# Attention with unsplit softmax weights and packed score rows

## The chip, the cores and the metric

The kernel runs on one core of one Trainium2 chip. The metric is the device time of one execution in microseconds (us), lower is better; the kernel before has a median of 3676.67 us over three runs (3674.7 to 3681.83).

## The reference

One layer of a hybrid backbone for two groups of tokens, 2048 sampled ones and 256 of a prompt, model width 1024. The part that the change touches is the attention of eight heads. A head's query has 64 plain and 32 rotary numbers, its keys likewise; values are 64 wide. The sampled tokens see 256 cached and their own 2048 keys, the prompt sees its own 256.

```python
s = (jnp.einsum('bqhd,bkhd->bhqk', q_blk[..., :QK_NOPE], k_nope)
     + jnp.einsum('bqhr,bkr->bhqk', q_blk[..., QK_NOPE:], kpe))
p = jax.nn.softmax(s.astype(jnp.float32) * scale, axis=-1).astype(v.dtype)
return jnp.einsum('bhqk,bkhd->bqhd', p, v)
```

Everything is float32. Around it stand, in order, the modulated norm with the input projection and a convolution (`front_phase`), the latent projections (`latents_phase`), the mixing of the branches (`mix_phase`), the output projection (`out_phase`), an expert choice (`topk_phase`), the experts (`moe_phase`) and the last norm (`final_phase`).

## The kernel before

The phases follow each other; the engines inside a phase are programmed separately and wait for each other by semaphores. Most products use a fast float32 format on TensorE (`F32R` tiles). To keep precision an operand x is split into `hi`, a rounded copy, and `lo` = x - hi, and one product becomes three: hi x hi, lo x hi, hi x lo.

`attention_phase` (from L785) works in steps. A step is one block of 512 queries (`BLOCKS`: four of 512 sampled tokens, one of 256 prompt tokens) against two key tiles of 128. Nine steps make a block, 37 a head, 296 in all; `Fori` loops over pairs of heads, three passes and a last pair written out. In a step:
- TensorE makes the scores, transposed (keys on partitions, queries along the row), in two of four banks of `sc`: per key tile three products over 97 or 96 rows (L1047 to L1049). The 97th row of the keys is 1 and that of the queries is minus the row maximum, so that the scores come out with the maximum taken off.
- TensorE makes the scores of a later step once more in the other layout, roughly, for the maximum alone (`max_products`, L899, four products of 256 columns into `mx`). They run two blocks ahead. VectorE takes the maximum (L1086) and at a block's end the maximum over the nine parts (L1089). TensorE turns it (`turn_max`, L906) and VectorE writes it as the 97th row of the queries (L1095).
- ScalarE takes exp (L962) and copies it rounded to `w_hi` (L968); VectorE subtracts to get `w_lo` (L1127).
- Two steps behind (`LAG`), TensorE multiplies the weights with the values, per key tile three products over 128 rows (L1021, L1023, L1024), into a bank of `acc`. `v_hi` has ones beyond the 64 value columns, so that the sum of the weights comes out in the same product. VectorE takes a finished block out (L1113), SP stores it.

The next head's keys, queries and values are split during this head: SP loads five pieces through one buffer `raw` (L870), ScalarE makes `hi` at steps 2, 5, 8, 11 and 13 (L947), GpSimd `lo` (L980). SP sends a head's loads and the stores of its blocks from one queue, in the order written.

Before the first step the same is done for head 0, and 19 rounds of maximum products run ahead of it (L899, into `mx` and two banks of `sc` in turn).

Of the kernel before, what the change touches and what calls it, by code (L numbers as in the profile page):

```python
# [14 lines left out]
F32 = mybir.dt.float32  # L15
F32R = mybir.dt.float32r
# [5 lines left out]
P = 128  # L22
# [14 lines left out]
H = 8  # L37
# [747 lines left out]
def attention_phase(nc, t, V, ident):  # L785
# [11 lines left out]
    STEPS = [(b, c) for b in range(NB) for c in range(NS)] + [(NB, 0)]  # L797
    G = len(STEPS)
    BH = NB + 1
    PIECES = 5  # L800
    AT_STEP = {2: 0, 5: 1, 8: 2, 11: 3, 13: 4}
    FIRST_MAX = 2 * NS + 1
    KC, QC = KEYS // 2, T // 2
    PAIRS = H // 2
    LAG = 2
    with ExitStack() as ctx:
        p = Scope(nc, ctx, "at")
        q_hi = [p.sb(f"q_hi{u}", [HQ + 1, T], F32R) for u in range(2)]
        q_lo = [p.sb(f"q_lo{u}", [HQ, T], F32R) for u in range(2)]
        k_hi = [p.sb(f"k_hi{u}", [HQ + 1, KEYS], F32R) for u in range(2)]  # L810
        k_lo = [p.sb(f"k_lo{u}", [HQ, KEYS], F32R) for u in range(2)]
        v_hi = [p.sb(f"v_hi{u}", [P, KEYS // P, P], F32R) for u in range(2)]
        v_lo = [p.sb(f"v_lo{u}", [P, KEYS // P, P], F32R) for u in range(2)]
        raw = p.sb("raw", [HQ, KC])
        w = p.sb("w", [P, 2, 2, BLK])
        w_hi, w_lo = p.sb("w_hi", [P, LAG + 1, 2, BLK], F32R), p.sb("w_lo", [P, LAG + 1, 2, BLK], F32R)
        o = p.sb("o", [DV + 1, 2, BLK])
        mpart = p.sb("mpart", [P, 4, NS])
        mfin = p.sb("mfin", [P, 4])
# [3 lines left out]
        raw_ld, kpe_ld, o_st = p.sem("raw_ld"), p.sems("kpe_ld", 2), p.sem("o_st")  # L823
        warm_ld = p.sems("warm_ld", 4)
        hi_piece, lo_piece, kpe_hi, kpe_lo = (p.sem(n) for n in ("hi_piece", "lo_piece", "kpe_hi", "kpe_lo"))
        s_mm, exp_done, hi_done, lo_done, pv_mm = (p.sem(n) for n in ("s_mm", "exp_done", "hi_done", "lo_done", "pv_mm"))
        m_mm, red_done, mfin_done, tr_done, row_done = (p.sem(n) for n in ("m_mm", "red_done", "mfin_done", "tr_done", "row_done"))
        o_done, o_free, const_done = (p.sem(n) for n in ("o_done", "o_free", "const_done"))

        SLOTS = 2  # L830

        def max_of(u, b, last):

            if b < 2:
                return u, b + 2
            if last and u == 1:
                return None
            return 1 - u, (b - 2 if b < NB else NB)

        def blocks_in(last):  # L840


            out, before = [], (0, NB)
            for u in range(2):
                for b in range(BH):
                    out.append((u, b, before))
                    before = max_of(u, b, last)
            return out

        def needs_row(h, b):  # L850

            return {0: 5 * h + 1, 1: 5 * h + 2, 2: 5 * h + 4, 3: 5 * h + 5, 4: 5 * h + 3}[b]

        def warm_raw(r):

            return w[:].rearrange("p a b n -> p (a b n)")[0:HQ, 0:KC] if r % 2 else raw[:]

        def warm_load(sp, r):
            if r >= 2:
                sp.wait_ge(lo_piece, r - 1)  # L860
                sp.wait_ge(kpe_lo, r - 1)
            src = t["k"][0, :, r * KC:(r + 1) * KC] if r < 2 else t["q"][0, :, (r - 2) * QC:(r - 1) * QC]
            dst = warm_raw(r)[0:NOPE, :] if r < 2 else warm_raw(r)[:, 0:QC]
            sp.dma_start(dst, src).then_inc(warm_ld[r], 16)

        def piece_load(sp, h, r):

            wait(sp, lo_piece, PIECES * h + r if r else PIECES * h - 1)
            if r < 2:
                sp.dma_start(raw[0:NOPE, :], t["k"][bass.ds(h, 1), :, r * KC:(r + 1) * KC].rearrange("o p n -> (o p) n")  # L870
                             ).then_inc(raw_ld, 16)
            else:
                sp.dma_start(raw[0:HQ, 0:QC], t["q"][bass.ds(h, 1), :, (r - 2) * QC:(r - 1) * QC].rearrange("o p n -> (o p) n")
                             ).then_inc(raw_ld, 16)

        def piece_aps(u, r, rows, h):

            src = warm_raw(r) if isinstance(h, int) and h == 0 else raw[:]
            if r < 2:
                c = slice(r * KC, (r + 1) * KC)  # L880
                return src[rows, :], k_hi[u][rows, c], k_lo[u][rows, c]
            if r < 4:
                c = slice((r - 2) * QC, (r - 1) * QC)
                return src[0:HQ, 0:QC], q_hi[u][0:HQ, c], q_lo[u][0:HQ, c]
            return (V[:, bass.ds(h, 1)].rearrange("p o k d -> p (o k) d"),
                    v_hi[u][:, :, 0:DV], v_lo[u][:, :, 0:DV])

        def warm_bank(m):

            return sc[:, 0:2, :].rearrange("p s (q n) -> p (s q) n", q=2) if m % 2 else mx[:]  # L890

        def max_products(pe, buf, b, c, count, out=None):

            out = mx[:] if out is None else out
            pe.wait_ge(lo_piece, count)
            tok, n = BLOCKS[b]
            k0 = c * 256 if b < NB else PAST + S
            for q in range(n // P):
                mm = pe.matmul(out[:, q, :], q_hi[buf][0:HQ, tok + q * P:tok + (q + 1) * P],  # L899
                               k_hi[buf][0:HQ, k0:k0 + 256], start=True, stop=True)  # L900
            return mm

        def turn_max(pe, b):

            for q in range(BLOCKS[b][1] // P):
                mm = pe.transpose(mx[0:1, q, 0:P], mfin[:, q:q + 1], ident[:])  # L906
            return mm

        with nc.Block() as block:
            @block.sync  # L910
            def _(sp):
                sp.sem_inc(o_free, SLOTS)
                for r in range(4):
                    warm_load(sp, r)
                    if r < 2:
                        sp.dma_start(warm_raw(r)[NOPE:HQ, :], t["kpe"][:, r * KC:(r + 1) * KC]).then_inc(kpe_ld[r], 16)

                def pair(i, last):
                    for u in range(2):
                        h = 2 * i + u  # L920
                        if not (last and u == 1):
                            for r in range(4):
                                piece_load(sp, h + 1, r)
                        for b, (tok, n) in enumerate(BLOCKS):
                            j = BH * h + b
                            sp.wait_ge(o_done, SLOTS + j + 1)
                            slot = (BH * u + b) % 2
                            sp.dma_start(t["o"][bass.ds(h * DV, DV), tok:tok + n], o[0:DV, slot, 0:n]).then_inc(o_st, 16)
                            sp.dma_start(t["sums"][bass.ds(h, 1), tok:tok + n], o[DV:DV + 1, slot, 0:n]).then_inc(o_st, 16)
                            sp.wait_ge(o_st, 32 * j + 32)  # L930
                            sp.sem_inc(o_free, 1)
                with sp.Fori(0, PAIRS - 1) as i:
                    pair(i, False)
                pair(PAIRS - 1, True)

            @block.scalar
            def _(act):
                act.sem_inc(exp_done, SLOTS)

                def split(u, h, r, rows=slice(0, NOPE)):  # L940
                    if isinstance(h, int) and h == 0:
                        if r < 4:
                            act.wait_ge(warm_ld[r], 16)
                    elif r < 4:
                        act.wait_ge(raw_ld, 16 * (4 * (h - 1) + r + 1))
                    src, hi, _ = piece_aps(u, r, rows, h)
                    act.activation(hi, src, ACT.Copy).then_inc(hi_piece, 1)  # L947
                for r in range(PIECES):
                    if r < 2:
                        act.wait_ge(kpe_ld[r], 16)  # L950
                        c = slice(r * KC, (r + 1) * KC)
                        act.activation(k_hi[1][NOPE:HQ, c], warm_raw(r)[NOPE:HQ, :], ACT.Copy).then_inc(kpe_hi, 1)
                    split(0, 0, r, slice(0, HQ))

                def pair(i, last):
                    for u in range(2):
                        h = 2 * i + u
                        for l, (b, c) in enumerate(STEPS):
                            g, slot, n = G * h + l, (G * u + l) % 2, BLOCKS[b][1]
                            act.wait_ge(s_mm, g + 1)  # L960
                            act.wait_ge(lo_done, g + 1)
# [7 lines left out]
                            if l in AT_STEP and not (last and u == 1):  # L969
                                split(1 - u, h + 1, AT_STEP[l])  # L970
# [1323 lines left out]
```

## Time and profile before

| | before |
|---|---|
| median of three runs | 3676.67 us |
| profiled execution, its own time | 3674.45 us |
| its span, first to last instruction | 3672.8 us |
| granted TensorE clock, mean over the span | 0.927 of 2.4 GHz |
| TensorE matmuls busy (page) | 3219.5 us, 88% |
| VectorE, ScalarE, GpSimd busy | 58%, 37%, 22% |
| attention, first load to last exp | 1070.8 to 2152.4 us |

A busy share is that of the whole span, over stages with different limits. A matmul's record is longer than the time after which the next one can start, because the array empties while the next fills; a stream of matmuls is measured from start to start. "x4" in a timeline means that four like instructions stand in one row, from the first one's start to the last one's end.

### The profile page before, as it was taken

What the parts mean: (1) busy time and instruction counts of PE and PEld (TensorE: products, weight loads), DVE (VectorE), ACT (ScalarE), POOL (GpSimd) and SP (SyncE); (2) the same over time, 40 slices, a digit from 0 to 9 for tenths busy, and PEclk for the clock granted to TensorE, in tenths of its full rate; (3) what the DMA queues carried; (4) which work ended last, traced back from release to release, by engine and by line L of the source; (5) the groups of instructions that cost most, each with busy time, mean ns of one, the idle gap of its engine ahead of it and who ended that gap; (6) DMA issues with size and microseconds to landing.
All of it is one profiled execution on the core that took longest, in us unless ns stands there. A gap on an engine that the chain in (4) does not pass through costs nothing. (4 is left out here: it accounts for less than half of the span.)

```text
span 3672.8 us, 43414 instructions
## 1 busy us (share of the span) xinstructions
PE 3219.5 (88%) x16306; PEld 2665.9 (73%) x16306; DVE 2114.4 (58%) x2258; ACT 1354.3 (37%) x1645; POOL 814.5 (22%) x395
## 2 busy tenths in 40 slices
PE   8999999984969999999999967979982899999991
PEld 7788888871437787777778845768871789999991
DVE  3437548475357677677677743435438445555553
ACT  3411111112335566566566651212320333333332
POOL 0000000002011001001101022214320765555551
PEclk7999999995988999999999988999985899999995
DMA  4313122122230000000000025455420566666656
GB/s 176 106 44 120 66 79 102 61 99 72 72 86 15 18 10 23 21 6 23 23 9 18 6 86 159 146 173 207 151 96 23 181 195 189 190 190 190 189 165 224
DMA packets 129947, 368.38 MB, mean 100 GB/s; under 512 B 17208, under 2 KB 36864, under 8 KB 120448
## 3 DMA queue, kind: packets, MB, share of 16 engines
q1 hardware_dynamic: 87552, 259.69, 21.5%
q0 software_dynamic: 22080, 73.51, 7.3%
q10 hardware_dynamic: 20160, 33.04, 2.4%
q8 instruction: 106, 1.74, 0.2%
q14 instruction: 49, 0.40, 0.0%
HBM read 263.17 MB, written 102.91 MB: 100 GB/s over the span
## 5 line engine op out<-in xcount | busy, mean ns | idle before, releaser
L1127 DVE TENSOR_TENSOR at_w_lo<-at_w,at_w_hi 128x1024 fp32r<-128x1024 f32 (+1 forms) x296 | 374.4, 1265 | 140.8 <-ACT at_w_hi L968 139.9
L962 ACT ACTIVATE at_w<-at_sc 128x1024 f32<-128x1024 f32 (+1 forms) x296 | 300.1, 1014 | 364.8 <-PE at_sc L1049 363.6
L1086 DVE TENSOR_REDUCE at_mpart<-at_mx 128x4 f32<-128x1024 f32 (+1 forms) x287 | 346.8, 1208 | 131.2 <-PE at_mx L899 131.0
L1894 POOL TENSOR_TENSOR moe_gu_lo<-moe_raw_gu,moe_gu_hi 128x2048 fp32r<-128x2048 f32 x64 | 298.2, 4664 | 134.9 <-ACT moe_gu_hi L1933 134.5
L492 DVE SCALAR_TENSOR_TENSOR fr_r<-fr_r,fr_dw 128x2334 f32<-128x2334 f32 x120 | 318.0, 2650 | 3.9
L968 ACT ACTIVATE at_w_hi<-at_w 128x1024 fp32r<-128x1024 f32 (+1 forms) x296 | 310.2, 1048 | 9.6
L367 PE MATMUL fr_po<-hT_hi,fr_w_hi 128*128 128x512 f32 (+1 forms) x800 | 297.5, 372 | 2.1 <-PE fr_tp L367 1.2
L367 PE MATMUL fr_po<-hT_hi,fr_w_lo 128*128 128x512 f32 (+1 forms) x800 | 295.0, 369 | 0.0
L367 PE MATMUL fr_po<-hT_lo,fr_w_hi 128*128 128x512 f32 (+1 forms) x800 | 294.9, 369 | 0.0
L2011 DVE TENSOR_TENSOR moe_d_lo<-moe_raw_d,moe_d_hi 128x1024 fp32r<-128x1024 f32 x64 | 190.2, 2972 | 107.8 <-ACT moe_d_hi L1954 107.8
L1047 PE MATMUL at_sc<-at_q_hi,at_k_hi 97*128 97x512 f32 (+1 forms) x592 | 238.7, 403 | 11.7 <-ACT at_w L962 11.7
L899 PEld LDWEIGHTS at_mx<-at_k_hi,at_q_hi 96*128 96x128 f32 x1132 | 175.4, 194 | 90.0 <-issue 49.6
L1021 PE MATMUL at_acc<-at_w_hi,at_v_hi 128*128 128x512 f32 (+1 forms) x592 | 233.0, 394 | 4.0 <-DVE at_o L1113 4.0
L1048 PE MATMUL at_sc<-at_q_hi,at_k_lo 96*128 96x512 f32 (+1 forms) x592 | 235.5, 398 | 0.0
L899 PE MATMUL at_mx<-at_k_hi,at_q_hi 96*128 96x256 f32 x1132 | 190.7, 290 | 50.9 <-POOL at_q_lo L980 28.1
L1049 PE MATMUL at_sc<-at_q_lo,at_k_hi 96*128 96x512 f32 (+1 forms) x592 | 234.2, 396 | 0.0
L1023 PE MATMUL at_acc<-at_w_hi,at_v_lo 128*128 128x512 f32 (+1 forms) x592 | 231.9, 392 | 0.0
L1024 PE MATMUL at_acc<-at_w_lo,at_v_hi 128*128 128x512 f32 (+1 forms) x592 | 231.0, 390 | 0.0
L286 ACT ACTIVATE fr_r<-fr_po 128x512 f32<-128x512 f32 (+1 forms) x100 | 55.5, 555 | 391.4 <-PE fr_po L367 391.4
L980 POOL TENSOR_TENSOR at_k_lo<-at_raw,at_k_hi 64x1280 fp32r<-64x1280 f32 (+1 forms) x15 | 46.2, 3080 | 672.3 <-ACT at_k_hi L947 672.3
L367 PEld LDWEIGHTS fr_po<-hT_hi,fr_w_hi 128*128 128x128 f32 x800 | 151.1, 189 | 38.8 <-issue 13.2
L367 PEld LDWEIGHTS fr_po<-hT_lo,fr_w_hi 128*128 128x128 f32 x800 | 151.1, 189 | 25.5
(323 smaller groups left out, 7404.2 us busy)
## 6 DMA issues: line engine op xcount, KB each, us to landing
moe_raw_gu<-w_gate_up SPq DMA_DIRECT2D x64, 1024.0 KB, 5.5
moe_raw_d<-w_down SPq DMA_DIRECT2D x64, 512.0 KB, 3.5
fr_wm<-w_ada_rows POOLq DMA_DIRECT2D x32, 512.0 KB, 4.7
gates_scratch<-fr_r ACTq DMA_DIRECT2D x64, 256.0 KB, 2.0
mx_gates<-gates_scratch SPq DMA_DIRECT2D x64, 256.0 KB, 4.0
fr_raw<-w_in SPq DMA_DIRECT2D x28, 512.0 KB, 4.3
fr_r<-x POOLq DMA_DIRECT2D x18, 512.0 KB, 4.7
op_m_raw<-mixed_scratch SPq DMA_DIRECT2D x9, 1024.0 KB, 5.9
```

Source lines behind the costliest of these rows:

```text
L367: mm = pe.matmul(out[:, 0:size], w[:, s, k, :], h[:, k, tok:tok + size], start=first, stop=final)
L492: dve.scalar_tensor_tensor(out=conv, in0=v[:, w:w + CW], scalar=scalar, in1=conv, op0=ALU.mult, op1=ALU.add).then_inc(taps, 1)
L899: mm = pe.matmul(out[:, q, :], q_hi[buf][0:HQ, tok + q * P:tok + (q + 1) * P], k_hi[buf][0:HQ, k0:k0 + 256], start=True, stop=True)
L962: act.activation(w[:, slot, :, 0:n], sc[:, 2 * slot:2 * slot + 2, 0:n], ACT.Exp, scale=SM_SCALE).then_inc(exp_done, 1)
L968: act.activation(w_hi[:, gu % (LAG + 1), :, 0:n], w[:, slot, :, 0:n], ACT.Copy).then_inc(hi_done, 1)
L1021: pe.matmul(bank, v_hi[u][:, k0 + k, :], w_hi[:, slot, k, 0:n], start=(c == 0 and k == 0), stop=False)
L1047: pe.matmul(bank, k_hi[u][:, keys], q_hi[u][:, tok:tok + n], start=True, stop=False)
L1048: pe.matmul(bank, k_lo[u][:, keys], q_hi[u][0:HQ, tok:tok + n], start=False, stop=False)
L1049: mm = pe.matmul(bank, k_hi[u][0:HQ, keys], q_lo[u][:, tok:tok + n], start=False, stop=True)
L1086: dve.tensor_reduce(mpart[:, 0:q, c], (mx[:] if src is None else src)[:, 0:q, :], AX.X, ALU.max).then_inc(red_done, 1)
L1127: dve.tensor_tensor(w_lo[:, s3, :, 0:n], w[:, slot, :, 0:n], w_hi[:, s3, :, 0:n].bitcast(F32), ALU.subtract).then_inc(lo_done, 1)
L1894: pool.tensor_tensor(gu_lo[:, slot], raw_gu[:, slot], gu_hi[:, slot].bitcast(F32), ALU.subtract).then_inc(glo_done, 1)
```

## The change

The attention phase is written anew for all eight heads in one straight program of 296 steps.
- The softmax weights `w` and the values `V` stay unsplit float32 and are multiplied as they are. A block's 512 queries are cut in two halves of 256, whose outputs go to the lower and the upper 64 partitions of `acc` (`values`): per step four products of 128 rows, 64 stationary columns and 256 moving columns. ScalarE's copy to `w_hi` and VectorE's subtraction to `w_lo` are gone.
- The sums of the weights no longer come out of the value products. VectorE adds up the weights of the first key tile of each step in `part`, GpSimd those of the second; at a block's end four products with `ones` give the sums.
- Of the three times 96 rows of scores, two full products of 128 rows are packed: `ka`/`qa` hold hi of both (96 rows) and the first 32 rows of the keys' lo, against a copy of the queries' hi; `kb`/`qb` the other 64 rows of the keys' lo and the 64 plain rows of the queries' lo. The rest, 32 rotary rows of the queries' lo and the maximum's row, is a product over 33 rows; it lies in partitions 0 to 32 for even key tiles and 64 to 96 for odd ones (`kr`, `qr`), and the two of a step follow each other.
- Four copies from SBUF to SBUF per head, on SP's queue, fill the second places of the packed tiles.
- The look-ahead of the maximum products is 11 steps; the value products are one step behind. The maximum's row is written twice. ScalarE takes finished blocks out.
- A head's keys and queries are loaded whole, in two transfers, and split in eight pieces: hi on ScalarE at steps 2, 5, 8 ... 23, lo on GpSimd (keys) and VectorE (queries).

```diff
+    LA = 11
+    NW = 4
+    PIECES = 8
+    KC, QC = KEYS // 4, T // 4
+    AT = {3 * r + 2: r for r in range(PIECES)}
 ...
             def _(sp):
+                def load(h):
+                    wait(sp, klo_piece, 8 * h)
+                    sp.dma_start(raw_k[0:NOPE, :], t["k"][h]).then_inc(k_ld, 16)
+                    wait(sp, qlo_piece, 8 * h)
+                    sp.dma_start(raw_q[:], t["q"][h]).then_inc(q_ld, 16)
 ...
+                    for b in range(BH):
+                        store(BH * h + b)
+                        if b == 0 and h + 1 < H:
+                            copy_keys(h + 1)
+                        if b == 1 and h + 1 < H:
+                            copy_queries(h + 1)
 ...
             def _(act):
+                for g, (h, b, c) in enumerate(STEPS):
+                    n = BLOCKS[b][1]
+                    act.wait_ge(s_mm, g + 1)
+                    if g >= NW:
+                        act.wait_ge(pv_mm, g - NW + 1)
+                        act.wait_ge(add_d, adds_over(g - NW))
+                        act.wait_ge(add_p, adds_over(g - NW))
+                    act.activation(w[:, g % NW, :, 0:n], sc[:, 2 * (g % 2):2 * (g % 2) + 2, 0:n], ACT.Exp, scale=SM_SCALE
+                                   ).then_inc(exp_done, 1)
+                    l = g % PER
+                    if l in AT and h + 1 < H:
+                        split(h + 1, AT[l])
+                    if g >= 2 and is_last(g - 2):
+                        take_out(block_of(g - 2))
 ...
             def _(pool):
+                for g, (h, b, c) in enumerate(STEPS):
+                    if g % PER in AT and AT[g % PER] < 4 and h + 1 < H:
+                        wait(pool, add_p, ADDS[g])
+                        split_keys(h + 1, AT[g % PER])
 ...
+                        before = w[:, (g - 1) % NW, 1, 0:n] if c == 1 else part[:, j % 2, 1, 0:n]
+                        pool.tensor_tensor(part[:, j % 2, 1, 0:n], before, w[:, g % NW, 1, 0:n], ALU.add).then_inc(add_p, 1)
 ...
             def _(pe):
+                def scores(g):
+                    h, b, c = STEPS[g]
+                    u, (tok, n) = h % 2, BLOCKS[b]
+                    wait(pe, exp_done, g - 1)
 ...
+                    for k in range(2):
+                        keys = slice((key_tiles(b, c) + k) * P, (key_tiles(b, c) + k + 1) * P)
+                        bank = sc[:, 2 * (g % 2) + k, 0:n]
+                        pe.matmul(bank, ka[u][:, keys], qa[u][:, tok:tok + n], start=True, stop=False)
+                        pe.matmul(bank, kb[u][:, keys], qb[u][:, tok:tok + n], start=False, stop=False)
+                    half = key_tiles(b, c) // 2 * P
+                    for k in range(2):
+                        rows = slice(k * NOPE, k * NOPE + ROPE + 1)
+                        mm = pe.matmul(sc[:, 2 * (g % 2) + k, 0:n], kr[rows, half:half + P], qr[u][rows, tok:tok + n],
+                                       start=False, stop=True)
+                    mm.then_inc(s_mm, 1)
 ...
+                def max_products(m):
 ...
+                    wait(pe, red_done, m - 1 if m < LA else m)
+                    if c == 0:
+                        wait(pe, row_done, 2 * block_of(m))
 ...
+                def values(g):
+                    h, b, c = STEPS[g]
+                    j, n = block_of(g), BLOCKS[b][1] // 2
+                    pe.wait_ge(exp_done, g + 1)
+                    if c == 0:
+                        wait(pe, o_done, j - 1)
+                    for k in range(2):
+                        for half in range(2):
+                            mm = pe.matmul(acc[half * DV:(half + 1) * DV, j % 2, 0:n], V[:, h, key_tiles(b, c) + k, :],
+                                           w[:, g % NW, k, half * n:(half + 1) * n],
+                                           start=(c == 0 and k == 0), stop=(is_last(g) and k == 1), skip_group_check=True)
+                    mm.then_inc(pv_mm, 1)
+                    if is_last(g):
+                        pe.wait_ge(add_d, ADDS[g + 1])
+                        pe.wait_ge(add_p, ADDS[g + 1])
+                        for k in range(2):
+                            for half in range(2):
+                                mm = pe.matmul(acc[half * DV:(half + 1) * DV, j % 2, 256:256 + n], ones[:],
+                                               part[:, j % 2, k, half * n:(half + 1) * n],
+                                               start=(k == 0), stop=(k == 1), skip_group_check=True)
+                        mm.then_inc(sum_mm, 1)
 ...
+                for g in range(G):
+                    m = g + LA
+                    scores(g)
+                    if m < G and STEPS[m][2] == 0:
+                        turn_max(block_of(m) - 1)
+                        if g:
+                            values(g - 1)
+                        max_products(m)
+                    else:
+                        if m < G:
+                            max_products(m)
 ...
+                        if g:
+                            values(g - 1)
+                values(G - 1)
 ...
             def _(dve):
+                for g, (h, b, c) in enumerate(STEPS):
+                    m = g + LA
+                    if m < G and STEPS[m][2] == 0 or m == G:
+                        write_row(block_of(m - 1))
+                    if m < G:
+                        reduce_max(m)
+                    if g:
+                        add(g - 1)
+                    if g % PER in AT and AT[g % PER] >= 4 and h + 1 < H:
+                        split_queries(h + 1, AT[g % PER])
+                add(G - 1)
```

## Rows read from the trace of the kernel before

**Rows 1.** Windows: stretch, then each engine's busy us, PEclk, DMA share, GB/s
```profile
1392.00:1516.00 124.00, 120.50 (x596) 98.68 (x595) 96.56 (x87) 81.64 (x79) 14.62 (x5) 1.00 0.07 17
```
**Rows 2.** Timeline of TensorE, one step: start us, duration us, instruction, count
```profile
1501.91 0.63 PE L899 MATMUL at_mx<-at_k_hi,at_q_hi 96*128 96x256 f32 x4
1502.38 0.40 PE L1021 MATMUL at_acc<-at_w_hi,at_v_hi 128*128 128x512 f32 x1
...
1502.85 0.39 PE L1024 MATMUL at_acc<-at_w_lo,at_v_hi 128*128 128x512 f32 x1
...
1503.76 0.40 PE L1047 MATMUL at_sc<-at_q_hi,at_k_hi 97*128 97x512 f32 x1
...
1505.16 0.52 PE L899 MATMUL at_mx<-at_k_hi,at_q_hi 96*128 96x256 f32 x3
```
**Rows 3.** Page, costliest groups: count, busy us, mean ns, idle before
```profile
L1127 DVE TENSOR_TENSOR at_w_lo<-at_w,at_w_hi 128x1024 fp32r<-128x1024 f32 (+1 forms) x296 | 374.4, 1265 | 140.8 <-ACT at_w_hi L968 139.9
L962 ACT ACTIVATE at_w<-at_sc 128x1024 f32<-128x1024 f32 (+1 forms) x296 | 300.1, 1014 | 364.8 <-PE at_sc L1049 363.6
L1086 DVE TENSOR_REDUCE at_mpart<-at_mx 128x4 f32<-128x1024 f32 (+1 forms) x287 | 346.8, 1208 | 131.2 <-PE at_mx L899 131.0
```
**Rows 4.** Timeline of TensorE, front stage, products into column quarters
```profile
272.67 1.04 PE L387 MATMUL fr_acc<-fr_wm,silu 128*2 128x512 f32 x8 [0.15 <-PE fr_po L367]
273.64 0.50 PE L367 MATMUL fr_po<-hT_hi,fr_w_hi 128*128 128x512 f32 x1
273.97 0.40 PE L367 MATMUL fr_po<-hT_hi,fr_w_lo 128*128 128x512 f32 x1
```
**Rows 5.** Timeline of TensorE, mixing stage, unsplit fp32 on the whole array
```profile
2250.62 3.59 PE L1345 MATMUL mx_var<-mx_sq,mx_mean_w 128*128 128x512 f32 x8
```
**Rows 6.** Timeline of TensorE, expert stage, around 32-row transposes
```profile
3001.81 0.62 PE L2042 MATMUL moe_py<-moe_d_hi,moe_h_lo 128*128 128x512 f32 x2
3002.35 0.43 PE L2035 MATMUL moe_u<-identity,moe_xg 32*128 32x32 f32 x4
3002.71 0.73 PE L2042 MATMUL moe_py<-moe_d_hi,moe_h_hi 128*128 128x512 f32 x2
```
**Rows 7.** Timeline of TensorE, the turned maximum at a block's end
```profile
1553.51 0.60 PE L906 MATMUL at_mx<-identity,at_mfin 128*1 128x128 f32 x4 [0.17 <-DVE at_mfin L1089]
```
**Rows 8.** Line L1095, the maximum's row: ns min/median/max
```profile
L1095 DVE TENSOR_SCALAR at_q_hi<-at_mx x40: 417/684/685, 1107.7 to 2102.4; 1x512 fp32r<-1x512 f32 x32, 1x256 fp32r<-1x256 f32 x8
```
**Rows 9.** Timeline of ScalarE, exp over a block's end in head 0
```profile
1152.72 1.03 ACT L962 ACTIVATE at_w<-at_sc 128x1024 f32<-128x1024 f32 x1 [1.14 <-PE at_sc L1049]
...
1156.73 1.03 ACT L962 ACTIVATE at_w<-at_sc 128x1024 f32<-128x1024 f32 x1 [0.84 <-PE at_sc L1049]
...
1160.58 1.03 ACT L962 ACTIVATE at_w<-at_sc 128x1024 f32<-128x1024 f32 x1 [1.73 <-PE at_sc L1049]
```
**Rows 10.** Timeline of ScalarE: first exp of heads 0, 2, 7, a key split, last exp
```profile
1128.24 1.02 ACT L962 ACTIVATE at_w<-at_sc 128x1024 f32<-128x1024 f32 x1 [34.91 <-PE at_sc L1049]
...
1269.47 1.27 ACT L947 ACTIVATE at_k_hi<-at_raw 64x1280 fp32r<-64x1280 f32 x1 [8.99 <-DMA at_raw<-k_scratch]
...
1392.19 1.02 ACT L962 ACTIVATE at_w<-at_sc 128x1024 f32<-128x1024 f32 x1 [4.32 <-PE at_sc L1049]
...
2041.85 1.03 ACT L962 ACTIVATE at_w<-at_sc 128x1024 f32<-128x1024 f32 x1 [3.10 <-PE at_sc L1049]
...
2152.36 0.60 ACT L962 ACTIVATE at_w<-at_sc 128x512 f32<-128x512 f32 x1
```
**Rows 11.** Timeline of GpSimd and VectorE, two subtractions that overlap
```profile
1270.81 2.90 POOL L980 TENSOR_TENSOR at_k_lo<-at_raw,at_k_hi 64x1280 fp32r<-64x1280 f32 x1 [94.06 <-ACT at_k_hi L947]
...
1272.76 2.04 DVE L1127 TENSOR_TENSOR at_w_lo<-at_w,at_w_hi 128x1024 fp32r<-128x1024 f32 x1 [8.19 <-ACT at_w_hi L968]
```
**Rows 12.** Timeline, the phase's first load and its first score product
```profile
1070.83 0.54 SPq L864 DMA_DIRECT2D at_raw<-k_scratch  x1
...
1125.29 0.77 PE L1047 MATMUL at_sc<-at_q_hi,at_k_hi 97*128 97x512 f32 x1
```

More of the change, by code:

```diff
@@ L820, in attention_phase @@
+        ka = [p.sb(f"ka{u}", [P, KEYS], F32R) for u in range(2)]
+        kb = [p.sb(f"kb{u}", [P, KEYS], F32R) for u in range(2)]
+        kr = p.sb("kr", [NOPE + ROPE + 1, KEYS // 2], F32R)
+        raw_k, raw_q = p.sb("raw_k", [HQ, KEYS]), p.sb("raw_q", [HQ, T])
+        w = p.sb("w", [P, NW, 2, BLK])
+        part = p.sb("part", [P, 2, 2, BLK])
+        ones = p.sb("ones", [P, DV])
+        o = p.sb("o", [P, 2, BLK])
+        mpart, mfin = p.sb("mpart", [P, 4, NS]), p.sb("mfin", [P, 4])
         sc = p.ps("sc", [P, 4, BLK])
@@ L828, in attention_phase @@
[L828 to L848, printed above, removed]
@@ L888, in warm_bank @@
[L888 to L901, printed above, removed]
@@ L911, in _ @@
             def _(sp):
[L912 to L931, printed above, removed]
@@ new lines, in _ @@
+                sp.dma_start(raw_k[NOPE:HQ, :], t["kpe"]).then_inc(kpe_ld, 16)
+                load(0)
+                copy_keys(0)
+                copy_queries(0)
+                for h in range(H):
+                    if h + 1 < H:
+                        load(h + 1)
+                    for b in range(BH):
[4 more added lines that the diff above has]
+                            copy_queries(h + 1)
@@ L936, in _ @@
+                for s in range(2):
+                    sp.wait_ge(o_st[s], 64 * (BH * H // 2))
             @block.scalar
             def _(act):
[L938 to L947, printed above, removed]
@@ L975, in _ @@
+                for g in (G - 2, G - 1):
+                    if is_last(g):
+                        take_out(block_of(g))
             @block.gpsimd
             def _(pool):
[L977 to L982 removed]
@@ new lines, in add @@
+                def add(g):
+                    h, b, c = STEPS[g]
+                    j, n = block_of(g), BLOCKS[b][1]
+                    if not joins(g):
+                        return
+                    dve.wait_ge(exp_done, g + 1)
+                    if c < 2:
+                        wait(dve, sum_mm, j - 1)
+                    else:
+                        dve.wait_ge(add_d, ADDS[g])
+                    if is_last(g) and c == 0:
+                        dve.tensor_copy(part[:, j % 2, 0, 0:n], w[:, g % NW, 0, 0:n]).then_inc(add_d, 1)
+                    else:
+                        before = w[:, (g - 1) % NW, 0, 0:n] if c == 1 else part[:, j % 2, 0, 0:n]
+                        dve.tensor_tensor(part[:, j % 2, 0, 0:n], before, w[:, g % NW, 0, 0:n], ALU.add).then_inc(add_d, 1)
```

383 lines of the change are left out of this document (162 added, 221 removed).

## The prediction

> **What bounds the kernel now.** I read the page first (busy shares and the 40 slices), then the table of windows over the attention stretch, then TensorE's timeline of one step, and last ScalarE's timeline at the ends of blocks and heads. In the window of a whole head TensorE is busy 120.5 of 124 us, VectorE 96.6, ScalarE 81.6, GpSimd 14.6, at the full granted clock [rows 1]. The timeline shows that TensorE's stream sets the pace. From one group of maximum products to the next is 3.25 us: twelve 512-column products, 0.91 us for the four from 1502.85 to 1503.76, so 0.2275 each, and 0.47 for four 256-column ones [rows 2]. The others have slack within it: in the mean exp takes 1.01, the maximum 1.21, the subtraction on VectorE 1.27 [rows 3]. What is lost lies elsewhere. At the end of a block two steps take 4.01 and 3.85 us, 1.35 more than two plain ones [rows 9]. In head 1, and so in 3 and 5, ScalarE stands 8.99 us for the next head's keys and the matmuls stop behind it [rows 10]. From first to last exp the stretch lasts 1024.1 us: seven heads of (2041.85 - 1128.24)/7 = 130.5 us, and a last one of 110.5 [rows 10]. Before it lie 54.5 us of loading and first maxima [rows 12].
>
> **The change: TensorE's step.** Per step of two key tiles (512 queries):
> - Scores. Four products over 128 rows remain whole: 4 x 0.2275 = 0.91 [rows 2]. The rest is two products over 33 rows, in the lower and the upper row half. No row shows two row halves side by side; column quarters stand for them. Eight records of 512 columns into four column quarters take 1.04 us [rows 4], the same eight on the whole array 3.59 [rows 5]: pieces in different parts of the array run at once. So the pair costs one product, 0.2275, at best, and 0.455 in sequence. I take the first.
> - Maximum products: the same, 0.47 [rows 2].
> - Values. V and the weights stay unsplit fp32. Such a product makes two records, each of twice its columns (3.59/8 = 0.43 us for 512 [rows 5]). Two key tiles by two column halves of 256 queries are eight records, two at a time: 4 x 0.213 = 0.853, against six products of 0.2275, 1.365, before. In sequence they would be 1.71; rows 4 all but exclude that.
> - Changes of tile. The step now goes whole, row half, whole, column half, whole: four changes. Leaving the column pieces [rows 4], the last record ends at 273.71. A record ends 0.165 after its stream (0.39 long, the next one 0.2275 later [rows 2]), so the array was free at 273.545; the next product starts at 273.64 and its successor comes 0.33 later, not 0.23. That is 0.095 of emptying and 0.10 of a weight load that nothing hides. After the 32-row pieces of the expert stage two products take 0.73 where two take 0.62 [rows 6], the same 0.11. I take 0.09 per change and 0.107 per uncovered load of 128 columns, 0.053 of 64: 4 x 0.09 + 3 x 0.107 + 0.053 = 0.734. The second row half needs a load of its own: 0.06, since four such loads with small products pass in 0.43 [rows 6]; bounds 0 and 0.107.
>
> Sum: 0.91 + 0.2275 + 0.06 + 0.47 + 0.853 + 0.734 = 3.25 us. The step is as long as before: 0.79 of streaming is saved (3.25 - 0.47 = 2.78 for the twelve products, 1.99 now) and 0.79 is paid for turning the array and loading it in the open. The bounds of the row half: if it turned nothing, the step would be 2.80 (without two changes of 0.197 and the 0.06); if it ran in sequence, 3.42 (0.2275 for the 0.06).
>
> The Trainium skill ("TensorE: Matmul & The Clock Gate", section "Measured speedup vs the span model") gives 3.07 times for four row pieces and 2.38 for three column pieces, some four fifths of ideal. By that the values would be an estimated 1.07 and the row pair 0.29, 0.28 more per step, 83 us over 296 steps. Which of the two holds is left to the second rival. Rows 4 and 5 disagree: 3.59/1.04 = 3.45 as the records stand, and 3.43/0.875 = 3.9 with the 0.165 end taken from both.
>
> **The other engines in the step.** ScalarE loses its copy of the weights and gains the take-out and eight smaller splits a head: far from full. VectorE swaps the subtraction of 1024 columns for an addition of 512 (0.65, half of rows 3), GpSimd gains one of 512 at 2.90/1280 us a column, 1.16 [rows 11]. These two disturb each other: a subtraction on VectorE that met GpSimd's from 1272.76 to 1273.71 took 2.04, not 1.23 [rows 11], so it stood for most of the overlap. In a plain step VectorE's 1.23 + 0.65 + at worst 1.16 = 3.04 still fits 3.25.
>
> **Ends of blocks.** (A) Where the look-ahead enters a new block, four transposes come in, 0.60 less the 0.165 end of a record, 0.43 [rows 7]. Then VectorE writes the maximum into two rows, not one: 2 x 0.684 [rows 8]. From the first transpose to the written rows are 0.43 + 0.2 (that end, and a semaphore) + 1.37 + 0.1 = 2.1 us, and the value products put between them cover 1.62: a wait of 0.48. A = 0.9. (B) After a block's last step the sum products wait for VectorE's last addition, which stands behind that step's maximum. With the step's start as 0, the maximum products end at 2.26 (0.91, 0.2875, 0.47 and three changes of 0.197), VectorE reduces from 2.47 to 3.70 and adds until 4.4; TensorE has ended the values at 3.26 and waits 1.2, with the next step's scores queued behind. Then come the sums, four fp32 products, 0.853. B = 2.04, and 1.6 for the short prompt block. Together 2.9 a block against 1.35 before.
>
> **Head by head.** 36 x 3.25 = 117.2; the prompt block's short step adds 2.3; five A 4.5; four B and a short one 9.8. The key splits on GpSimd (two of 640 columns, 1.45 each by rows 11) stand before its addition at steps 2, 5, 8 and 11; the one at step 8 is a block's last, and keeps VectorE's and GpSimd's additions back: 1.5 (0 to 3). SP issues the next head's keys only after the four stores of the last head's prompt block, so ScalarE waits for them at step 2; all but some 0.7 of that is slack of TensorE's two score buffers (0 to the 8.99 of rows 10). The SBUF copies that fill the packed halves go out behind the stores by steps 11 and 23, a dozen steps (some 40 us) before the next head reads them: 0; if late, a wait ahead of a head's first scores. Sum 136.0, against 130.5: this removes the 8.99 us stops, and pays for them at the blocks. Seven heads: +38. The last head, with eleven steps without maxima (0.67 shorter each) and no loads, is 123.0 against 110.5: +12.5.
>
> **Before the first step.** 11 rounds of maxima instead of 19 save some 8 x 1.23 = 10 on VectorE; whole-head loads without waits between halves save some 6; eight query subtractions of 0.65 on VectorE cost 5, and 7 more while GpSimd subtracts two 2560-column rope pieces of 5.8 each: -4 (-16 to +5). The tail is the same within 1.
>
> Sum: +38 + 12.5 - 4 = +46.5 on the profiled execution's 3674.45 (span 3672.8), so 3721; the median of the runs is 2.2 above that execution, within their spread.
>
> **Rivals.**
> 1. Turning the array is cheaper than rows 4 and 6 tell, since neither shows a change to half its rows or columns. For: loads of the two halves might be fetched ahead. Against: the two places that rows show agree to 0.01. With half of 0.734 saved, 0.367 x 296 = 109 us less, 3612; it decides from 0.16 a step. Chance 0.26.
> The Trainium skill ("TensorEngine Tiling (Array Packing)", section "Tiling Modes") says that changing the mode, though not the tile within it, drains the array; no run here shows it for halves.
> 2. Pieces side by side hinder each other, or the row halves do not run together at all. For: no row shows row pieces together, and as the records stand rows 4 and 5 give 3.45 of 4. Against: without the ends they give 3.9. At 3.45 of 4 the values would take 0.99 and the row pair 0.26, +0.17; the row pair in sequence costs the same, 0.2275 for 0.06. 0.17 x 296 = 50, 3771. Chance 0.13.
> That is the rule of the Trainium skill on packing, weighed above; its figures would make it an estimated 3804.
> 3. VectorE becomes the bound through GpSimd's additions: from 1.38 us for one of them VectorE's 3.25 is full, and each 0.1 more is 30 us. 3800. Chance 0.06.
> 4. The change does not do what it says: the column halves in sequence, +0.853 x 296 = 252, 3973. Chance 0.03.
> My forecast has 0.52, with 3680 to 3765 its own range (0.1 a step is 30 us, the block ends +-20). Faster than before is thus rival 1 and a little of the forecast's lower end: 0.28; within 0.2%, 3669 to 3684, which is about what a measurement here can tell from no change: 0.06; slower 0.66. The range leaves out a part of rival 1 below and rivals 3 and 4 above: 3610 to 3790.
>
> **What would show it.** In the changed kernel's timeline: from one exp to the next 3.25 us in a plain step; the two 33-row products starting within 0.11 of each other; 0.2 of extra time at each of four changes; 4.2 and 5.3 us in steps of A and B, with TensorE waiting for VectorE's addition at B and for the row writes at A; heads all alike near 136. An exp-to-exp time under 3.1 would make rival 1 right and the sign wrong; 3.4 and more, rival 2.

## The result and the profile after

The changed kernel has a median of 3736.97 us (3723.21 to 3746.07, four runs) against 3676.08 (3674.7 to 3681.83) on the same chip: 1.0149 times, 95% interval 1.0125 to 1.0173. It is 61 us slower; the forecast was 46.5. The profiled execution took 3746.07 (span 3744.4).

Windows of the profile after, in the columns of [rows 1]: all of head 4, a stretch behind a block's end, and four plain steps.

```profile
1716.00:1854.00 138.00, 127.25 (x724) 73.11 (x722) 85.87 (x93) 44.55 (x50) 56.84 (x42) 0.99 0.13 30
1582.40:1589.20 6.80, 6.80 (x22) 3.87 (x21) 1.23 (x1) 1.51 (x2) 1.26 (x1) 0.50 0.07 16
1603.00:1616.00 13.00, 12.24 (x72) 6.95 (x72) 11.05 (x15) 4.67 (x5) 3.82 (x3) 1.00 0.00 1
```

In the first TensorE is busy 127 of 138 us, less densely than before; in the second its granted clock is 0.50, 1.2 GHz. Eight such stretches, 51 us in all, begin between the first and the last exp (before: three, 27.3 us). TensorE's timeline, first at a block's end in head 3, then over one plain step (the counterpart of [rows 2]):

```profile
1578.00 1.08 PE L1060 MATMUL at_acc<-at_w,V 128*64 128x256 f32 x8
1581.53 1.14 PE L1069 MATMUL at_acc<-at_part,at_ones 128*64 128x256 f32 x8 [2.44 <-POOL at_part L1000]
1582.59 0.80 PE L1022 MATMUL at_sc<-at_qa,at_ka 128*128 128x512 f32 x1
...
1600.75 1.08 PE L1060 MATMUL at_acc<-at_w,V 128*64 128x256 f32 x8
1601.77 0.50 PE L1022 MATMUL at_sc<-at_qa,at_ka 128*128 128x512 f32 x1
1602.11 0.40 PE L1023 MATMUL at_sc<-at_qb,at_kb 128*128 128x512 f32 x1
1602.35 0.40 PE L1022 MATMUL at_sc<-at_qa,at_ka 128*128 128x512 f32 x1
1602.58 0.40 PE L1023 MATMUL at_sc<-at_qb,at_kb 128*128 128x512 f32 x1
1602.91 0.49 PE L1027 MATMUL at_sc<-at_qr,at_kr 33*128 33x512 f32 x2
1603.34 0.74 PE L1048 MATMUL at_mx<-at_ka,at_qa 96*128 96x256 f32 x4
1604.00 0.87 PE L1060 MATMUL at_acc<-at_w,V 128*64 128x256 f32 x6
```

From the values at 1600.75 to those at 1604.00 are 3.25 us, as before. The eight value records take 1.02 to the next start (1601.77), four pairs and a change. The pair L1027 takes 0.49 for two records of about 0.49: they stand on each other. A product after a change is followed 0.34 later (1601.77 to 1602.11), in a stream 0.235.

The page's groups of the side engines (the counterpart of [rows 3]):

```profile
L1108 DVE TENSOR_REDUCE at_mpart<-at_mx 128x4 f32<-128x1024 f32 (+1 forms) x291 | 352.1, 1210 | 400.5 <-PE at_mx L1048 399.9
L1000 POOL TENSOR_TENSOR at_part<-at_part,at_w 128x512 f32<-128x512 f32 x224 | 301.4, 1346 | 308.2 <-ACT at_w L953 299.9
L1134 DVE TENSOR_TENSOR at_part<-at_part,at_w 128x512 f32<-128x512 f32 x224 | 204.7, 914 | 13.7 <-ACT at_w L953 13.1
```

ScalarE's exps: first of heads 0 and 7, the last, the late keys of one head, and a block's end behind a key split (the counterpart of [rows 9, 10]):

```profile
1126.56 1.02 ACT L953 ACTIVATE at_w<-at_sc 128x1024 f32<-128x1024 f32 x1 [31.47 <-PE at_sc L1027]
...
1559.04 0.74 ACT L926 ACTIVATE at_ka<-at_raw_k 64x640 fp32r<-64x640 f32 x1 [5.19 <-DMA at_raw_k<-k_scratch]
...
1716.14 1.02 ACT L953 ACTIVATE at_w<-at_sc 128x1024 f32<-128x1024 f32 x1 [1.68 <-PE at_sc L1027]
1722.91 1.02 ACT L953 ACTIVATE at_w<-at_sc 128x1024 f32<-128x1024 f32 x1 [5.75 <-PE at_sc L1027]
...
2102.04 1.02 ACT L953 ACTIVATE at_w<-at_sc 128x1024 f32<-128x1024 f32 x1 [6.87 <-PE at_sc L1027]
...
2220.73 0.60 ACT L953 ACTIVATE at_w<-at_sc 128x512 f32<-128x512 f32 x1 [0.97 <-PE at_sc L1027]
```

Seven heads take (2102.04 - 1126.56)/7 = 139.35 us each (130.5 before), the last 118.7 (110.5). Against before, with the two spans: 7 x 8.83 = 61.8, last head +8.2, first exp 1.7 earlier, tail 3.3 longer; sum 71.6 = 3744.4 - 3672.8. That execution is the slowest of its four, so it shows more than the 61 us between the medians.

GpSimd's timeline at the block's end in head 3 that TensorE's shows above:

```profile
1576.00 2.10 POOL L972 TENSOR_TENSOR at_ka<-at_raw_k,at_ka 32x640 fp32r<-32x640 f32 x1
1578.18 1.53 POOL L972 TENSOR_TENSOR at_kb<-at_raw_k,at_ka 32x640 fp32r<-32x640 f32 x1
1579.79 1.59 POOL L1000 TENSOR_TENSOR at_part<-at_part,at_w 128x512 f32<-128x512 f32 x1
```

The sums wait 2.44 us for GpSimd's last addition, which stands behind two key splits, and TensorE's next scores stand behind the sums. From 1582.4 on the granted clock is 0.50: the first score product behind the stop takes 0.80 (1582.59), the same one at full clock 0.50 (1601.77).

What TensorE waited for from the first to the last exp (us in total, times, longest):

```profile
PE at_acc L1069 <- DVE at_part L1134: 24.4, 23, 1.4
PE at_mx L1048 <- DVE at_qr L1117: 17.5, 31, 0.6
PE at_acc L1069 <- POOL at_part L1000: 16.8, 7, 2.4
PE at_acc L1069 <- DVE at_part L1131: 6.5, 7, 0.9
```

The sums (L1069) waited 47.7 us in all for the last additions, the maximum products 17.5 for the row writes.

### The profile page after: what moved, and what is told of

The parts are those of the page before. It is cut to its first block and busy times, and to the rows that moved or that the text cites. A ratio compares the mean times of both kernels' runs of the same rounds, so it can differ in the third digit from the quotient of the medians.

```text
span 3744.4 us, 44663 instructions
## 1 busy us (share of the span) xinstructions
PE 3252.5 (87%) x17218; PEld 2442.6 (65%) x17218; DVE 2022.9 (54%) x2285; ACT 1059.2 (28%) x1413; POOL 1167.4 (31%) x685
## 5 line engine op out<-in xcount | busy, mean ns | idle before, releaser
L1000 POOL TENSOR_TENSOR at_part<-at_part,at_w 128x512 f32<-128x512 f32 x224 | 301.4, 1346 | 308.2 <-ACT at_w L953 299.9
L1060 PE MATMUL at_acc<-at_w,V 128*64 128x256 f32 (+1 forms) x2368 | 321.9, 393 | 4.6 <-ACT at_w L953 4.6
L1022 PE MATMUL at_sc<-at_qa,at_ka 128*128 128x512 f32 (+1 forms) x592 | 265.3, 449 | 0.0
L1048 PE MATMUL at_mx<-at_ka,at_qa 96*128 96x256 f32 x1148 | 217.2, 312 | 53.4 <-ACT at_qa L929 21.0
L1048 PEld LDWEIGHTS at_mx<-at_ka,at_qa 96*128 96x128 f32 x1148 | 158.7, 194 | 133.1 <-issue 133.1
L1023 PE MATMUL at_sc<-at_qb,at_kb 128*128 128x512 f32 (+1 forms) x592 | 238.7, 404 | 0.0
L1134 DVE TENSOR_TENSOR at_part<-at_part,at_w 128x512 f32<-128x512 f32 x224 | 204.7, 914 | 13.7 <-ACT at_w L953 13.1
L1060 PEld LDWEIGHTS at_acc<-at_w,V 128*64 128x64 f32 x2368 | 144.6, 137 | 92.8 <-issue 12.8
L1022 PEld LDWEIGHTS at_sc<-at_qa,at_ka 128*128 128x128 f32 x592 | 114.6, 194 | 115.1 <-issue 98.8
L367 PEld LDWEIGHTS fr_po<-hT_lo,fr_w_hi 128*128 128x128 f32 x800 | 150.9, 189 | 25.5
L367 PEld LDWEIGHTS fr_po<-hT_hi,fr_w_lo 128*128 128x128 f32 x800 | 151.0, 189 | 25.1
```

Source lines behind the costliest of these rows:

```text
L367: mm = pe.matmul(out[:, 0:size], w[:, s, k, :], h[:, k, tok:tok + size], start=first, stop=final)
L1000: pool.tensor_tensor(part[:, j % 2, 1, 0:n], before, w[:, g % NW, 1, 0:n], ALU.add).then_inc(add_p, 1)
L1022: pe.matmul(bank, ka[u][:, keys], qa[u][:, tok:tok + n], start=True, stop=False)
L1023: pe.matmul(bank, kb[u][:, keys], qb[u][:, tok:tok + n], start=False, stop=False)
L1048: mm = pe.matmul(max_bank(m)[:, q, :], qa[u][0:HQ, tok + q * P:tok + (q + 1) * P], ka[u][0:HQ, k0:k0 + 256], start=True, stop=True)
L1060: mm = pe.matmul(acc[half * DV:(half + 1) * DV, j % 2, 0:n], V[:, h, key_tiles(b, c) + k, :], w[:, g % NW, k, half * n:(half + 1) * n], st ...
```

## The experiments

All start from the changed kernel and are timed against the kernel before (some 3681 us in each group). Step k of a head is the time from its exp k to the next, counted from 0; at step 9 the sums of the head's first block are made, at steps 18, 27 and 36 those of the others but the prompt's. Step times are medians over the first seven heads, heads are means; " ..." in an edit marks lines or ends of lines left out.

**The two rest products in one row half** (e5_same_half).

```diff
-                        rows = slice(k * NOPE, k * NOPE + ROPE + 1)
+                        rows = slice(0, ROPE + 1)
 ...
```

> Both rest products of a step use the same row half (65 rows from row 0, the keys of all tiles in one array of twice the columns); nothing else changes. Theory that two products in different row halves run side by side: here they go one behind the other, so a plain step grows from 3.25 us by the second product's 0.2275 less some of the load that it may hide (0.17 to 0.23): step 3.42 to 3.48, 296 steps, 50 to 68 us: about 3795 beside a kernel before at 3676. Rival (row halves gave nothing, the step was 3.25 for other reasons): step 3.25 and 3737, the changed kernel's time.

Measured: 3799.47 (3797.74 to 3802.16), 1.0326 times (1.0309 to 1.0343). The plain step is 3.47:

```profile
1621.58 0.73 PE L1027 MATMUL at_sc<-at_qr,at_kr 33*128 33x512 f32 x2
1622.24 0.74 PE L1048 MATMUL at_mx<-at_ka,at_qa 96*128 96x256 f32 x4
```

From the pair to the maximum products are now 0.66, not 0.43. The second product, 0.2275 in a stream, costs 0.23 here and nothing that shows in different row halves: the row halves do run together, as in the theory.

**The rest over the whole array** (e1_whole_rest): two sets of rest keys of 97 rows with zeros in the other's place.

```diff
-                        mm = pe.matmul(..., kr[rows, half:half + P], qr[u][rows, tok:tok + n],
+                        mm = pe.matmul(..., kr[k][:, half:half + P], qr[u][:, tok:tok + n],
```

> The two 33-row products become two products over all 97 rows with zeros in the rows of the other key tile, so the array is not turned for them: more streaming, two changes of tile fewer. If the changes cost 0.197 us each, the plain step goes from 3.25 to 3.25 - 2 x 0.197 - 0.06 + 0.23 = 3.03 us and the kernel from 3737 to about 3672. Rival: the changes are not what costs, and the pair's running side by side is a gain: 3.25 + 0.23 = 3.48 us, some 3805.

Measured: 3703.59 (3695.49 to 3716.79), 1.0061 times (1.0036 to 1.0085). The plain step is 3.08, heads 133.7:

```profile
1581.08 0.39 PE L1024 MATMUL at_sc<-at_qb,at_kb 128*128 128x512 f32 x1
1581.31 0.62 PE L1027 MATMUL at_sc<-at_qr,at_kr 97*128 97x512 f32 x2
1581.76 0.64 PE L1048 MATMUL at_mx<-at_ka,at_qa 96*128 96x256 f32 x4
1582.33 1.08 PE L1060 MATMUL at_acc<-at_w,V 128*64 128x256 f32 x8
```

From the last whole score product to the values are 1.25 us (1581.08 to 1582.33), in the changed kernel 1.42 (1602.58 to 1604.00). The 0.17 are two changes of 0.197 saved and a product of 0.2275 paid. Packing the rest rows costs more than it saves.

**Maximum products ahead of the scores** (e2_max_first): the step goes whole, row half, column half, one change fewer.

```diff
+                    if first:
+                        max_products(m)
                     scores(g)
 ...
```

> In the steps whose look-ahead is the third part of a block or later the maximum products go ahead of the scores, so that both run whole, and the row half is followed directly by the column halves: three changes of tile instead of four, nothing else. If a change costs 0.197, the plain step is 3.05 us. The maximum is then taken before the values end, so the wait for the addition at a block's end (1.2 us) should go as well, against some 0.55 us a block where the maximum products come too early for VectorE: 7 x 0.197 - 0.55 + 1.2 = 2.0 us for each of 32 blocks, 65 us: 3672. Rival: an uncovered weight load, not the change, is what costs; the step stays 3.2 or more, and 3700 comes out.

Measured: 3698.79 (3694.05 to 3718.68), 1.005 times (1.0025 to 1.0074). The plain step is 3.05, 0.20 shorter for one change, as in the theory. But the waits of the sums did not go: they fell from 47.7 us in all to 31.9 (steps 9 and 18 still 5.94 and 5.32). And the step behind a turned maximum grew from 3.33 to 4.41: moved ahead, the maximum products wait 20.8 us in all for VectorE's reduction, 4.3 in the changed kernel.

**Late sums** (e3_late_sums): the sum products of a block come one step later, behind the next step's values.

```diff
                             values(g - 1)
+                        if g > 1:
+                            sums(g - 2)
 ...
```

> The four sum products of a block come one step later, behind the next value products, so that nothing waits for the last additions. If block ends cost what was forecast, the step with the sums falls from 5.3 to about 4.1 us, and the one after a key split on GpSimd (8.0 to 8.8) to the same, with no half-clock stretch behind it: 40 x 1.2 + 7 x 2.5 = 65 us less, 3672. Rival: the additions are only late because the whole step is, and the wait moves into the next step: 3737 as before.

Measured: 3669.05 (3659.61 to 3685.33), 0.9965 times (0.9949 to 0.9981): 0.35% faster than before. The block end in head 4:

```profile
1670.78 1.08 PE L1060 MATMUL at_acc<-at_w,V 128*64 128x256 f32 x8
1671.69 1.03 PE L1073 MATMUL at_acc<-at_part,at_ones 128*64 128x256 f32 x8
1672.66 0.50 PE L1022 MATMUL at_sc<-at_qa,at_ka 128*128 128x512 f32 x1
```

No wait of the sums is left; the block end costs the sums alone, 0.86 (steps 3.25 and 4.11). Heads fall from 139.35 to 129.4, and stretches at half clock from 51 to 10.2 us (one, which begins in a stop of 2.72 us for the late keys of head 5). Of all single edits this is worth most, 68 us.

**Splits moved** (e4_split_steps).

```diff
-    AT = {3 * r + 2: r for r in range(PIECES)}
+    AT = {10: 0, 12: 1, 14: 2, 19: 3, 20: 4, 21: 5, 22: 6, 23: 7}
```

> The next head's keys are split at steps 10, 12, 14 and 19 instead of 2, 5, 8 and 11, its queries at 20 to 23; nothing else changes. If the late keys at step 2 and GpSimd's splits ahead of its last addition at step 8 cost what the trace of the changed kernel shows (0.9 and 4.5 us a head), 7 x 5 = 36 us go: 3701. Rival: the split only moves, and its queue at GpSimd delays the additions of steps 17 and 18 instead: 3730 to 3740.

Measured: 3728.69 (3719.46 to 3737.32), 1.013 times (1.0102 to 1.0158): the rival's time, though not at its steps. Steps 2 and 9 came down to 3.25 and 5.23, with no stretch at half clock, but behind the splits that now follow each other steps 22 to 25 are 4.10, 4.38, 4.38 and 5.24, and TensorE's waits for VectorE's reductions grow from 4.3 to 25.5 us in all. All heads but the first (139.1) are 137.7.

**All additions on VectorE** (e8_vector_adds_all).

```diff
-    dve.tensor_tensor(part[:, j % 2, 0, 0:n], before, w[:, g % NW, 0, 0:n], ALU.add) ...
+    dve.tensor_tensor(part[:, j % 2, :, 0:n], before, w[:, g % NW, :, 0:n], ALU.add) ...
 ...
-    pool.tensor_tensor(part[:, j % 2, 1, 0:n], before, w[:, g % NW, 1, 0:n], ALU.add) ...
```

> Only change to the changed kernel: VectorE makes both halves' additions in one instruction over 2 x 512 columns (some 1.25 us), GpSimd makes none. Theory (the long step 9, 8.0 to 8.8 us in four heads, is GpSimd's last addition queued behind two key splits): step 9 falls to 5.3 to 5.9, the half clock behind it goes; other block ends grow by 0.5 (the last addition takes 1.25 for 0.7): 4 x 3 + 24 x half of some 24 us saved, 31 x 0.5 lost: about 3725. Rival (VectorE is the limit once it adds all: 1.1 reduction + 1.25 addition + splits of 1.4 in a step of 3.25): steps with query splits 14, 17, 20, 23 grow by 0.6 or more, 3760.

Measured: 3773.73 (3761.66 to 3786.32), 1.0262 times (1.0228 to 1.0295). My theory fell. Without any addition on GpSimd step 9 is still 7.48 (8.28 in the changed kernel); TensorE, then VectorE and GpSimd there:

```profile
1441.26 1.08 PE L1045 MATMUL at_acc<-at_w,V 128*64 128x256 f32 x8
1444.31 1.29 PE L1053 MATMUL at_acc<-at_part,at_ones 128*64 128x256 f32 x8 [1.97 <-DVE at_part L1118]
```

```profile
1437.14 1.22 DVE L1118 TENSOR_TENSOR at_part<-at_part,at_w 128x1024 f32<-128x1024 f32 x1
...
1439.41 2.38 DVE L1118 TENSOR_TENSOR at_part<-at_part,at_w 128x1024 f32<-128x1024 f32 x1
1441.71 1.21 DVE L1092 TENSOR_REDUCE at_mpart<-at_mx 128x4 f32<-128x1024 f32 x1
1442.84 1.42 DVE L1118 TENSOR_TENSOR at_part<-at_part,at_w 128x1024 f32<-128x1024 f32 x1
```

```profile
1439.15 1.56 POOL L971 TENSOR_TENSOR at_ka<-at_raw_k,at_ka 32x640 fp32r<-32x640 f32 x1 [6.63 <-ACT at_ka L926]
1440.78 2.39 POOL L971 TENSOR_TENSOR at_kb<-at_raw_k,at_ka 32x640 fp32r<-32x640 f32 x1
```

The wait moved to VectorE: 1.97 instead of 2.44. An addition of 1.22 took 2.38 while GpSimd split keys (1439.15 to 1443.17). The rival's time came true, but not its place: plain steps stay 3.25, the block ends lose, and 89 us run at half clock; a head takes 143.3, 3.9 more than in the changed kernel. Moving the additions to one engine does not remove the wait; taking the sums away from right behind the last addition does (late sums).

**Late sums and maximum products first** (e6_late_and_max_first): both edits above.

> Two edits of earlier runs together: the sum products one step after the block's last values, and the max products ahead of the score products. Theory (each takes another loss: the block end's wait, and one of four changes of tile per step): 3669 of the late sums less 0.20 x some 260 steps = 3617; plain step 3.05, first step after a block 3.9. Rival (TensorE gains nothing where another engine's chain is the limit at 3.05: ScalarE's exp, VectorE's reduction and addition): plain steps of some blocks stay near 3.2, 3645 or more.

Measured: 3665.58 (3654.24 to 3676.53), 0.9962 times (0.994 to 0.9984): no gain over late sums that the runs can tell, as the rival has it, though plain steps do not stay near 3.2. The plain step is 3.05, but steps 4, 8 and 21 are 4.79, 4.38 and 4.13. At step 8 TensorE waits for VectorE's reduction, as it does 28.1 us in all (4.4 with late sums alone):

```profile
1537.38 0.71 PE L1048 MATMUL at_mx<-at_ka,at_qa 96*128 96x256 f32 x4 [0.54 <-DVE at_mpart L1126]
```

**The same with other split steps** (e7_late_max_first_splits).

```diff
+    AT = {4: 0, 6: 1, 11: 2, 13: 3, 15: 4, 18: 5, 21: 6, 23: 7}
```

> As the run with late sums and max products first, and the next head's splits are moved from steps 2, 5, 8, ... 23 to steps 4, 6, 11, 13 (keys) and 15, 18, 21, 23 (queries), away from the late load at step 2 and from GpSimd's last addition at step 8. Theory (the late keys cost 0.85 us in each of 7 heads, GpSimd's backlog is hidden by the late sums already): 6 us less than without this edit, 3611. Rival (the keys' copies by DMA now come late, since keys are split until step 13 in both, and splits two steps apart hold back VectorE or GpSimd): no gain or up to 20 us more, 3617 to 3637.

Measured: 3670.94 (3662.97 to 3678.73), 0.9969 times (0.9958 to 0.9981): no gain. Step 2 fell to 3.05, but step 16 became 6.99: the query split of step 15 stands in VectorE's queue ahead of the maximum's rows, and TensorE waits for these, with 51 us at half clock as in the changed kernel.

```profile
1444.86 0.71 PE L1048 MATMUL at_mx<-at_ka,at_qa 96*128 96x256 f32 x4 [2.66 <-DVE at_qr L1135]
```

```profile
1439.79 1.75 DVE L1120 TENSOR_TENSOR at_qb<-at_raw_q,at_qa 64x576 fp32r<-64x576 f32 x1
1441.57 1.71 DVE L1120 TENSOR_TENSOR at_qr<-at_raw_q,at_qa 32x576 fp32r<-32x576 f32 x1
1443.31 1.40 DVE L1135 TENSOR_SCALAR at_qr<-at_mx 1x512 fp32r<-1x512 f32 x2
```

**Late sums and early load** (e9_late_sums_early_load): the next head's load follows the copies of the head before on SP's queue.

```diff
+                load(1)
                 for h in range(H):
-                    if h + 1 < H:
-                        load(h + 1)
 ...
                             copy_queries(h + 1)
+                            if h + 2 < H:
+                                load(h + 2)
 ...
```

> As the run with late sums, and the load of a head's keys and queries is issued behind the last copy of the head before it (after the second block's store) instead of at that head's start, behind the fourth block's store. Theory (step 2 waits for the keys' load, which starts only when the block before has been stored): steps 2 to 4 come down from 7.49, 0.90, 2.84 to 3.25 each and the head from 129.4 to 127.9: 7 heads x 1.5 = 10 us less than late sums alone, 3659. Rival (the first step's split on ScalarE or GpSimd is what holds step 2): 3669.

Measured: 3655.92 (3653.91 to 3673.69), 0.9942 times (0.9922 to 0.9962). As in the theory steps 2 to 4 are 3.24, 3.25, 3.26 and heads 127.8: the stores in front of the load on SP's queue made the keys late.

**And the rest over the whole array** (e10_late_early_whole_rest).

> Late sums, early load, and the rest as two 97-row products over the whole array (no row halves). Theory (the row pair costs two changes of tile per step, and the second product of 0.2275 costs less than they do): plain step 3.08, 0.17 less in some 260 steps = 44: 3615. Rival (step after step the block turn's chain on VectorE is the limit, so TensorE's gain is waited away): 3650.

Measured: 3620.25 (3611.47 to 3623.26), 0.9827 times (0.9808 to 0.9846). As in the theory the plain step is 3.08; heads are 122.5, and no stretch is at half clock.

**And one row for the maximum** (e11_late_early_whole_one_row).

```diff
-                    for row in (ROPE, NOPE + ROPE):
+                    for row in (ROPE,):
 ...
```

> As the run before it, and the negative maximum is written in one row of the query rests for both key tiles (both sets of rest keys have their row of ones there), so VectorE writes one row of 0.68 us for two in each block turn. Theory (the step of a block turn is 0.94 longer than a plain one since score products and the next max reduction stand behind the second row write): that step comes down by 0.68, 31 times = 21: 3594. Rival (the turn waits for the reduction and the transposes, and the second row write is hidden): no change, 3615.

Measured: 3595.46 (3591.03 to 3605.62), 0.9766 times (0.9749 to 0.9782). The step of the turn falls from 4.12 to 3.51, 0.61 of the 0.68. In the run before it TensorE waited there, here it does not:

```profile
1636.41 0.71 PE L1049 MATMUL at_mx<-at_ka,at_qa 96*128 96x256 f32 x4 [0.57 <-DVE at_qr L1128]
```

```profile
1622.82 0.74 PE L1049 MATMUL at_mx<-at_ka,at_qa 96*128 96x256 f32 x4
```

This kernel is faster than the one before by 86 us.

## Why the prediction was right

- **The plain step** was to be 3.25 and is 3.25; without maximum products it is 2.56 (0.69 less, 0.67 forecast). Its parts were tested one by one: side by side in row halves costs one product (in the same half 0.22 more); the value pairs start 0.216 apart behind the first, where 0.213 was taken; one change removed gave 0.20, two gave 0.17 plus the 0.2275 of the second product. Rival 1 would have needed a step under 3.1, rival 2 one of 3.4, rival 4 eight value records one after the other. That the sum comes out to the hundredth is in part luck. The extra load of 0.06 does not show: the saving of 0.17 is 0.394 - 0.2275 without it. In its place the four whole scores with their change take 1.14 (1.11 by the forecast's terms), the values with theirs 1.01 to 1.02 (1.00). The 0.43 of an fp32 product's record, written as 3.59/8 (which is 0.449), is right only with the 0.165 end taken off; the sum's 0.213 rests on that. The packing factors of the Trainium skill ("TensorE: Matmul & The Clock Gate", section "Measured speedup vs the span model"), given for four row pieces and three column pieces, made the values an estimated 1.07. For the two halves here the trace does not agree: four times 0.216 are 0.86.
- **Turned maximum (A)**: steps of 4.19 (4.2 forecast), with TensorE waiting 0.57 for the row write (0.48). The one-row run shows the cause. A turn's second step, 3.33, has 0.08 on top.
- **Block ends (B)**: 5.32 at step 27 (5.3). Step 18 is 5.77, with a query split close before the last addition; in the last head, which splits nothing, it is 5.22, and step 9 is 5.23. With the clock full, the end behind a key split is 6.77 in heads 2 and 4, 3.52 over a plain step, where 2.04 + 1.5 was forecast. GpSimd, not VectorE, ended that wait.
- **Late keys**: steps 2 to 4 hold 0.71 too much on the mean (0.7; from nothing in head 0 to 1.28 in head 6). With late sums they hold 1.48 (11.23 for three steps), and the early load returned all of it.
- **What was mis-sized** is the sum B over a head: 139.35 against 136.0, with heads from 137.3 to 142.4 that were to be alike. Steps 9 and 10 together average 12.42 where heads 2 and 4, at full clock, have 10.02: 2.4 of the missing 3.35 us per head. The other block ends at half clock (7.34 and 7.47 instead of 5.77 and 5.87) add 0.7. The forecast priced the stop, not the half clock that often follows it. Taking the stops of the sums away took the 51 us to 10.2 (late sums), and with the early load and the whole-array rest to none. What decides whether a given stop is followed by half clock stays open: in heads 2 and 4 the same 2.44 us wait at step 9 was not, and each kernel has one profiled execution.
- **Smaller misses**: last head 118.7 (123.0 forecast; its step 27, with no reduction ahead of the last addition, is 3.59), first exp 1.7 us earlier (4), tail +3.3 (within 1). The time came near the forecast in part because the first of these makes up for some of the missed half clock: on the profiled execution +23.8 (seven heads, 61.8 against 38) - 4.3 + 2.3 + 3.3 = 25.1, which is 3746.1 - 3721.0.
- **Rival 3** did not come in, though its condition nearly did: GpSimd's addition takes 1.35 on the mean (1.16 forecast, 1.38 named). VectorE's takes 0.91 (0.65 forecast), so it does not stand for all of GpSimd's, and VectorE is busy 11.05 of 13 us in plain steps. With the same additions the step of the whole-array rest is 3.08: VectorE does not set the 3.25.

## What to carry over

Count the changes of tile in a step and price each at what the trace shows (0.2 us here) before packing rows: a product of 33 rows side by side saved 0.23 and cost two changes. A reduction that must follow a block's last step belongs one step later in the queue of the engine that sets the pace: the wait was 0.9 to 2.4 us, and the granted clock often fell in it or behind it. On in-order queues an instruction that another engine waits for (the maximum's row, the next head's load) goes ahead of the bulk work.

## What had not been expected of the hardware

- The granted clock fell to 0.50 for 3.4 to 10.2 us though TensorE was busy before and behind. In the changed kernel five of the eight stretches begin in, or within 1 us behind, stops of 2.11 to 2.44 us at step 9, two behind stops of 1.43 and one behind a stop of 0.90; stops of the same lengths passed without it. The length of a stop alone does not tell: late sums with early load has two stretches of 3.4 us behind stops of about 0.6, while the run with the splits moved, with stops of up to 1.2, has none, nor have e10 and e11.
- That VectorE and GpSimd disturb each other was known from rows 11; the sizes were not. An addition of 1024 columns on VectorE took 1.22 us alone and up to 2.61 beside GpSimd's key splits; one of 512 columns took 0.68 alone, 0.91 on the mean, and up to 2.08 beside them.
